# Three orders of work in a hybrid convolution, GLA and expert layer: the pieces of a weight load, the place of a wait, and the place of a block-table computation

## The diff under test

Three things are changed. The 2 MB of conv output weights come in two loads of 512 columns in place of three of 256, 256 and 512 columns, and ScalarE waits for each where its first columns are split. In the first group of columns of the GLA output product, TensorE waits for the low part `samples0` (the sample columns of slices 0 to 3) before the first slice, in place of before slice 0, which is the fifth in order. On VectorE, the work of block 0 in the expert stage (`dve_block(0, 0, ...)`) stands ahead of the block-table computation in place of behind it.

```diff
@@ -273,8 +273,7 @@
         high_made = sem("high_made")
         low_made = sem("low_made")
         slab_done = sem("slab_done")
-        conv_w_loaded = [sem(f"conv_w_loaded{b}") for b in range(3)]
-        CONV_W_COLS = (slice(0, 256), slice(256, 512), slice(512, D))
+        conv_w_loaded = [sem(f"conv_w_loaded{b}") for b in range(2)]
         wo_loaded = [sem(f"wo_loaded{b}") for b in range(4)]
         small_w = sem("small_w")
         early_loaded = sem("early_loaded")
@@ -676,8 +675,8 @@
             sp.wait_ge(gw_free, NCH)
             for b in range(4):
                 load_s0(b)
-                if b < 3:
-                    cs = CONV_W_COLS[b]
+                if b < 2:
+                    cs = slice(b * D // 2, (b + 1) * D // 2)
                     sp.dma_start(cw_raw[:, :, cs], a["w_conv_out"][0][:, cs].rearrange("(k p) n -> p k n", p=P)) \
                       .then_inc(conv_w_loaded[b], 16)
             sp.wait_ge(oT_ready, NCH)
@@ -1341,10 +1340,8 @@
             for j in range(KC):
                 pe.wait_ge(low_made, low(f"gl{j}"))
                 if j == 0:
-                    pe.wait_ge(low_made, low("samples1"))
+                    pe.wait_ge(low_made, low("samples0"))
                     for k in K_ORDER:
-                        if k < CC:
-                            pe.wait_ge(low_made, low("samples0"))
                         pe.wait_ge(low_made, low(f"o{k}"))
                         for q in range(3):
                             last = gla_k(j, k, q)
@@ -1853,8 +1850,8 @@
             split_high("v", v_stack[0:3 * R, :], vch[0][0:3 * R, :])
             act.wait_ge(lev_ready, NCH * (LV + 2) + 4)
             for j in range(KC):
-                if j in (0, 2, 4):
-                    act.wait_ge(conv_w_loaded[j // 2], 16)
+                if j % 4 == 0:
+                    act.wait_ge(conv_w_loaded[j // 4], 16)
                 split_high(f"cw{j}", cwH[:, :, j * P:(j + 1) * P], cw_raw[:, :, j * P:(j + 1) * P])
                 if j in (3, 5, 7):
                     evict_conv(j - 3)
@@ -2612,6 +2609,7 @@
             weight_low(W_GATE, 0, 0)
             x_low(0, 0)
             weight_low(W_UP, 0, 0)
+            dve_block(0, 0, True, None, first=True)
             dve.wait_ge(const_ready, 7)
             c3 = cnt[0:16, :].unsqueeze(2).broadcast_to([16, NE, NBX])
 
@@ -2634,7 +2632,6 @@
             dve.drain()
             dve.tensor_copy(m_int, m_out).then_inc(more_made, 1)
 
-            dve_block(0, 0, True, None, first=True)
             dve_block(1, 1, True, None)
             dve.wait_ge(more_rows, 16)
             mli, mlf = (x.rearrange("e (s w) -> e s w", w=2) for x in (mls_i, mls_f))
```

## The computation

```python
def decoder_layer(x, ...):
    proj = rms_norm(x, norm_mix) @ w_in            # one projection, split by columns
    conv_out, new_buf = conformer_conv(u_glu, ...) # depthwise conv, layer norm, silu, then @ w_conv_out
    o, new_s = gla_recurrence(q, k, v, log_a, s0, chunk)
    gla_out = (rms_norm(o) * silu(r)) @ w_gla_out
    h = x + (gc * conv_out + gg * gla_out) @ w_out
    return h + hier_moe(rms_norm(h), ...), new_buf, new_s

def hier_moe(x, ...):                              # 32 experts, top 2 in one group
    # tokens listed by expert, in blocks of ROUTE_BLOCK = 128 rows
    hidden = silu(xblk @ w_g[e]) * (xblk @ w_u[e])
    return hidden @ w_d[e]                         # weighted and summed by token
```

## The kernel as it stood

| | |
|---|---|
| time, median of 3 | 1727.75 us |
| the profiled execution's own time | 1727.75 us |
| its span in the trace | 1726.1 us |
| TensorE busy | 1660.8 us, 96% |
| VectorE busy | 1256.2 us, 73% |
| ScalarE busy | 922.9 us, 53% |
| GpSimd busy | 243.7 us, 14% |
| moved | 367.06 MB, mean 213 GB/s |
| landing of the three loads of the conv output weights, from their issue | 6.0, 10.4 and 14.1 us (smallest, median, largest) |
| TensorE's first matmul on those weights | starts at 735.34 us |

### Its profile

The page is one execution under the profiler, slowest core; times in us unless marked ns, Lnnn a source line. Parts: engine busy times, 40 slices in busy tenths (PEclk is TensorE's granted clock), DMA queues, the critical chain, the costliest instruction groups (busy, mean ns, idle before and its releaser), DMA issues.

```text
span 1726.1 us, 24859 instructions
## 1 busy us (share of the span) xinstructions
PE 1660.8 (96%) x8940; PEld 1462.0 (85%) x8940; DVE 1256.2 (73%) x2086; ACT 922.9 (53%) x1177; POOL 243.7 (14%) x266
## 2 busy tenths in 40 slices
PE   6999999999999999999999999999999999999992
PEld 6999987777999999879998878888888888887781
DVE  5235799986766667655464558998989988888883
ACT  5263122216433344326343337887888787777784
POOL 4100111110000000011001223511111111121110
PEclk9999999999999999999999998999999999999996
DMA  6402223231243323356343339999999999999975
GB/s 201 144 26 75 74 99 106 93 114 58 91 133 105 92 92 93 102 196 214 122 168 120 110 123 367 365 369 375 365 386 388 385 389 387 381 376 376 371 269 207
DMA packets 104032, 367.06 MB, mean 213 GB/s; under 512 B 14509, under 2 KB 58753, under 8 KB 90128
## 3 DMA queue, kind: packets, MB, share of 16 engines
q1 hardware_dynamic: 80976, 308.76, 48.0%
q0 software_dynamic: 22768, 57.19, 10.3%
q10 hardware_dynamic: 208, 0.08, 0.0%
HBM read 325.19 MB, written 61.22 MB: 224 GB/s over the span
## 4 chain that ended last, share of the span: by engine, by line
PE 71%; PEld 15%; DMA 6%; DVE 3%; issue 2%; ACT 1%; DVEq 0%; PEldq 0%; SPq 0%; ACTq 0%; POOLq 0%
PE bank L1023 68%; PEld bank L1023 15%; DMA wraw_down<-in_w_expert_down 3%; PE bank L1476 2%; DMA wraw_up<-in_w_expert_up 1%; PE bank L1500 1%; DMA fbuf<-h_scr 1%; DVE gwork L2028 1%; DMA uo<-in_x_prompt 0%; PE bank L1388 0%; DVE wL_down L2028 0%; PE bank L1032 0%; DMA h_scr<-ybuf,kdT 0%; PEld bank L1235 0%; ACT L1580 0%
## 5 line engine op out<-in xcount | busy, mean ns | idle before, releaser
L2028 DVE TENSOR_TENSOR wL_down<-wraw_down,wH_down 128x1024 fp32r<-128x1024 f32 x140 | 162.1, 1219 | 29.8 <-ACT wH_down L1580 29.7
L2028 DVE TENSOR_TENSOR wL_up<-wraw_up,wH_up 128x2048 fp32r<-128x2048 f32 x72 | 161.6, 2285 | 22.5 <-ACT wH_up L1580 22.5
L2028 DVE TENSOR_TENSOR wL_gate<-wraw_gate,wH_gate 128x2048 fp32r<-128x2048 f32 x72 | 161.7, 2287 | 12.9 <-ACT wH_gate L1580 12.8
L1580 ACT ACTIVATE wH_up<-wraw_up 128x2048 fp32r<-128x2048 f32 x72 | 134.0, 1910 | 66.7 <-DMA wraw_up<-in_w_expert_up 45.2
L2153 DVE SCALAR_TENSOR_TENSOR ybuf<-uo,gwork,ybuf 128x1024 f32<-128x1024 f32 x120 | 153.6, 1280 | 6.1 <-issue 6.1
L1580 ACT ACTIVATE wH_down<-wraw_down 128x1024 fp32r<-128x1024 f32 x140 | 136.6, 1053 | 13.6 <-DMA wraw_down<-in_w_expert_down 13.4
L967 POOL DMA_INDIRECT h_scr<-ybuf,kdT x36 | 76.6, 2128 | 434.4 <-ACT ybuf L1580 415.6
L1580 ACT ACTIVATE stage<-bank 128x512 f32<-128x512 f32 (+3 forms) x65 | 34.6, 547 | 193.3 <-PE bank L1023 183.3
L1580 ACT ACTIVATE wH_gate<-wraw_gate 128x2048 fp32r<-128x2048 f32 x72 | 134.6, 1933 | 1.7 <-DMA wraw_gate<-in_w_expert_gate 1.6
L1023 PE MATMUL bank<-nTH,gateH 128*128 128x352 f32 x384 | 132.2, 344 | 0.7 <-issue 0.6
L1023 PE MATMUL bank<-nTH,slabH 128*128 128x352 f32 x384 | 125.6, 327 | 2.6 <-DVE nTL L2028 1.8
(11 more groups left out here) (334 smaller groups left out, 4258.0 us busy)
## 6 DMA issues: line engine op xcount, KB each, us to landing
wraw_gate<-in_w_expert_gate SPq DMA_DIRECT2D x36, 2048.0 KB, 16.3
wraw_up<-in_w_expert_up SPq DMA_DIRECT2D x36, 2048.0 KB, 16.3
wraw_down<-in_w_expert_down SPq DMA_DIRECT2D x36, 2048.0 KB
slab_raw<-in_w_in SPq DMA_DIRECT2D x7, 2048.0 KB, 8.3
gate_scr<-stage POOLq DMA_DIRECT2D x16, 528.0 KB, 4.2
vr_scr<-stage POOLq DMA_DIRECT2D x32, 256.0 KB, 2.3
gate_raw<-in_w_in SPq DMA_DIRECT2D x16, 512.0 KB, 9.3
vrbuf<-vr_scr SPq DMA_DIRECT2D x16, 512.0 KB, 7.1
```

The source lines that it names most:

```text
L1580: return act.activation(out, in_, func, **kw)
L2028: return dve.tensor_tensor(out, x, y, op)
```

## Timing with the edit

The edit cost 0.52% of the run time.

With the change the kernel took 1737.85 us (median of 4 runs, 1736.47 to 1739.25), against 1727.45 us for the kernel before (4 runs): a ratio of 1.0052, 95% interval 1.0038 to 1.0066, so it is slower by about half a per cent. The ratio stands for 9.0 us, the two medians differ by 10.4 us. In all, 30 executions of the changed kernel were timed, with a median of 1736.53 us (1731.78 to 1739.58), so the four of the comparison lie a little high. The profiled execution took 1735.89 us, its span is 1734.3 us, 8.2 us more than before. TensorE is busy 1666.7 us (1660.8 before), VectorE 1256.3 us (1256.2 before): no work was added, TensorE only waits more and runs longer at a lower clock.

What follows compares the result with a forecast made beforehand. The prediction took TensorE to set the time from the convolution's output product on; 0 + 1.3 + 4 - 3.5 = +1.8 us, or +2.5 us with a sagging clock, gave 1730.3 us, range 1727.8 to 1735.0.

Steps and rivals of the forecast that it cites:

- its sum: Whole kernel: 0 + 1.3 + 4 - 3.5 = +1.8 us, or +2.5 us with a clock that sags a little after the stall.
- the reordering on VectorE: Expert stage, blocks 0 to 3: hidTL late, TensorE stalls about 2.8 us; with the late gather together about +4 us.
- the one that gave its cost back: Expert stage, 1450 to 1650 us: loads never run dry, so block 1's delay mostly shrinks weight waits; -3.5 us.
- The clock: Behind the stall: a clock that sags a little takes the sum from +1.8 to +2.5 us.
- The late GpSimd chain: Expert stage: chain begins at about 1075 instead of 1056.77; block 3's gather may come 1 or 2 us late for TensorE.
- The weight loads: Conv output weights: first piece lands 1.3 us later, ScalarE's split starts about 732.8, TensorE wants it at 735.34; term 0.
- The sample columns: First GLA product: with the wait moved ahead, TensorE stands from 800.7 to about 802.0; +1.3 us.
- The rival named in the prediction: Expert stage not held by transfers: nothing given back, 1.3 + 4 us stay, slower clock; 1734 us, 0.35% slower; no separate chance.

## Review

### Why the prediction was wrong

The prediction said 1730.3 us, within 1727.8 to 1735.0; the kernel took 1737.85 us, 10.4 us more than before. By the ratio of 1.0052 the rise is 9.0 us. The direction of its sum was right, its size was not, and most of its chance, 0.58, lay on a change within 0.2%.

**The main cause is the reordering on VectorE, and the step that failed is the one that gave its cost back.** With block 0 ahead of the table arithmetic, and nothing else changed, the kernel took 1736.19 us against 1727.27 us, a ratio of 1.0053 (1.0036 to 1.0070); the whole change has 1.0052. The prediction had TensorE stand 2.8 us before the first down product because hidTL, the low part of block 0's hidden values, comes late; it stood 2.84 us in the profile. It then said that of about 4 us in these blocks 3.5 us would be given back between 1450 and 1650 us, as the loads never run dry. They do. Each load is issued when TensorE has freed its buffer: the gap between the issues of an up and the next down load grew from 5.5 us (1072.65 to 1078.11) to 11.5 us (1076.36 to 1087.86), and from 1080 to 1090 us the transfers moved 214 GB/s in place of 390. That is 1.8 MB less, or 4.5 us at 390 GB/s. The gate load behind it was issued 9.8 us late (1093.31 in place of 1083.55 us), as late as TensorE was at block 3. From 1100 to 1450 us TensorE is busy without a gap before and after the change (350.00 of 350.00 us), so there a delay just stays. Behind that, the waits for weights moved along instead of shrinking: 9.8 us late at 1475 us, TensorE was still 7.9 us late at 1641 us. With the reordering alone it was 6.1 us late at block 3, 6.1 us at 1481 us and 5.8 us at the end of the span, 1.35 us of it brought along from ahead of the stage. The 3.8 us of idle time from 1450 to 1650 us had been read as a reserve; they would be one only if loads ran ahead while TensorE stands still. That hardly anything comes back is measured; that the held-up issues are the reason is read from the traces, and no run gave the weights more buffers.

**The clock was undersized.** The prediction allowed 0.7 us for a clock that sags after the stall. Behind the 2.84 us wait the granted clock fell to its lower level (1.2 GHz of 2.4 GHz): 0.63 us for a matmul of 0.39 us, and 0.93 and 0.73 as means of 1070 to 1080 and 1080 to 1090 us. That is some 3.2 us, an estimate from these rows. Wait and clock together make the 6.0 us by which TensorE fell back between block 0 and block 3 (9.75 minus 3.76). The Trainium skill, in "TensorE: Matmul & The Clock Gate", section "HAM oscillation — how this bites in real kernels", describes this for a kernel that waits some 3 to 5 us for each transfer: such a wait throttles TensorE again, and the next products start cold. The traces agree for the waits of 4.09 us (VectorE held up) and 4.91 us (the signal to GpSimd late). Here the clock fell behind the shorter wait of 2.84 us as well, and behind 0.81 us at the conv weights, while behind the 1.31 us wait for the sample columns it stayed up.

**The late GpSimd chain was named as 1 to 2 us on top; it is a second wait beside the first, not a term added to it.** With the table made in its old place and only the signal to GpSimd given after block 0, hidTL was on time, TensorE waited 4.91 us for the rows of block 3, and the kernel took 1736.02 us (ratio 1.0054). With the signal on time and VectorE held up for 4.3 us before hidTL, it took 1734.75 us (ratio 1.0042) without any wait for a gather. In the changed kernel only the first wait shows; the gathered rows have landed by 1087.6 us, and block 3 begins at 1093.75 us. They would have landed about when TensorE wanted them without the first wait and its clock (1093.75 less 6.0 us), so that the first wait hides a second one there is an inference, not a measurement.

**The weight loads were priced at 0 and cost about 2.5 us.** The prediction had the first megabyte land 1.3 us later than half a megabyte, from 386 GB/s and as though nothing else moved. 386 GB/s is the trace's mean from 1043 to 1066 us; from 724 to 736 us the kernel before moved 265 GB/s. ScalarE's split began 3.8 us later (735.31 in place of 731.50). TensorE's first matmul on it came 1.4 us late, 0.5 us of which it brought along (0.81 us were its wait), and behind it the clock was halved once more: 0.72 from 736 to 742 us, and TensorE was 2.9 us late at the next state product. With the two loads alone the kernel took 1729.74 us against 1727.27 us (ratio 1.0015); with two loads of which the first is small, 1728.79 against 1728.47 us (0.9999). So it is the size of the first load. Other transfers share these microseconds: SyncE issues a 0.5 MB load of states before and behind each of the first two pieces, and 1.07 MB of GpSimd's own transfers were issued within 2 us of the first piece. The Trainium skill says in "DMA: Bandwidth & Descriptors", section "Queues, rings and completion order", that each DMA engine takes turns between the queues that have work for it; the later landing agrees with that but doesn't prove it, as the share of each transfer wasn't measured.

**The sample columns were right:** 1.3 us was forecast, 1.31 us measured, at full clock. Alone they moved the time to 1729.20 us (ratio 1.0014, 1.0001 to 1.0027).

The rival named in the prediction, with nothing given back and a slower clock, was the true one in kind, at 1734 us. It was too low by the clock behind the wait and by the weight loads.

What stays open: the medians of the single parts rise by 2.5, 1.9 and 8.9 us, together 13.3 us, more than the 10.4 us of the whole (9.0 us by its ratio, about what the reordering costs alone). In the traces the changed kernel made up 0.6 us in the router stage and 1.9 us between 1475 and 1641 us. The intervals of the parts are wide enough to hold the rest, so whether the three costs simply add isn't settled. The profiled execution of the reordering alone was 2.6 us faster than the median of its runs, and what the slower ones lost is in no trace. Two traces also differ by themselves: with nothing changed ahead of it, the first GLA output matmul began at 800.71, 800.30, 801.56 and 802.28 us in four kernels, so where no wait and no slower matmul shows it, a difference of 1 to 2 us between two traces proves nothing.

### What to carry to other kernels

Waits for a busy stream of transfers are no reserve when each load is issued by the progress of the engine that waits: first ask whether the loads go on being issued while that engine stands still. Before moving work behind something else on a helper engine, list everyone who waits for its result and for what now comes after it: here there were two, TensorE by way of hidTL and by way of GpSimd's gather, and either delay alone cost 6 to 9 us, where the arithmetic that was moved takes 3.4 us. Keep the first piece of a load small where an engine waits for it, and price a wait of TensorE with the clock behind it, from the same trace.

### What the runs showed of the hardware

- A wait of TensorE of 2.84 us cost some 3.2 us more by the clock in the changed kernel. In the kernel with the reordering alone the same wait was followed by a shorter stretch at the lower clock: 0.63 us for a matmul until 1080.1 us, 3.2 us behind the end of the wait, against 1085.3 us, 6.1 us behind it. There the clock cost some 1.9 us (block 3 fell back by 4.8 us in the stage, 2.84 us of it the wait). The price of the same wait differs between executions.
- Behind a wait of only 0.74 to 0.81 us before the first conv matmul the clock fell as well; TensorE had waited 1.9 to 2.1 us for a state load a few microseconds earlier. The kernel before has that earlier wait, too (1.96 us), and no second one, and its clock from 736 to 742 us is 1.00. A wait of 1.31 us behind some 60 us of dense products changed nothing.
- GpSimd took 4.75 and 9.21 us to issue its gathers for blocks 3 and 4 in the kernel with the late signal, where most issues take 0.9 to 2.1 us, while the transfers moved over 400 GB/s. The kernel before has such issues, too: 8.66 us for a scatter at 1080 us, 5.56 us for a gather at 1089 us and 5.65 us for a scatter at 1099 us. Why they last so long wasn't tried.
